# Four instead of eight projection units of the first mLSTM head inside the sample attention

## The chip, the cores and the metric

The kernel runs on 1 core of one Trainium2 chip. The metric is the device time of one execution in microseconds, the median of several runs; lower is better. Engines are named as the profile names them: PE (TensorE's matmuls), PEld (its weight loads), DVE (VectorE), ACT (ScalarE), POOL (GpSimd) and SP (SyncE, which issues most DMAs here).

## What is computed

One step of a hybrid decoder layer for a prompt of 2048 tokens and a sample group of 8 sequences with 8 new tokens each. The input projection feeds five mLSTM heads and six attention heads; then come an output projection and a feed-forward block. Two parts matter here: the attention of the sample group over its cached keys and values, and the q and k inputs of the mLSTM heads, which are projected, pass a causal convolution over four taps and a SiLU.

```python
a = rms_norm(x, g_mix_pre)
z = a @ w_in
...
qk, new_conv = causal_conv(qk_pre, conv_buf, w_conv)
qk = jax.nn.silu(qk)
q_m = qk[..., :D_M].reshape(B, T, H_M, HD_M)
k_m = qk[..., D_M:].reshape(B, T, H_M, HD_M) * (HD_M ** -0.5)
...
k_all = jnp.concatenate([kv_past[:, :, 0].astype(k_a.dtype), k_a], axis=1)
v_all = jnp.concatenate([kv_past[:, :, 1].astype(v_a.dtype), v_a], axis=1)
h_a = dilated_attention_sample(q_a, k_all, v_all, slopes)
```

## The kernel before

The program runs in stages, each a block in which every engine has its own list of instructions, in order; semaphores tie the lists together, and all engines meet at the end of a stage. The change touches two stages: `stage_sample_and_gates` (the sample attention, with the gates of the mLSTM beside it, about 413 to 520 us of the span) and the start of `stage_mlstm` behind it. Every order in them is written out by hand; there is no scheduler.

**Units.** For one mLSTM head, `HeadUnits` computes the projected, convolved q and k in 10 units: 5 of q, then 5 of k. Of each five, four take 512 prompt tokens and the last one the 64 sample tokens. A unit is 24 matmuls on PE (8 row tiles of the weights times three products of split halves, lines 119 to 121) into one PSUM bank. ACT then copies it out (`keep_unit`, lines 1040 to 1051; its last copy makes the first tap), DVE adds the other taps (`convolve`, line 1098), ACT makes a tanh (`tanh_unit`, line 1058), DVE the product (`silu`, line 1107). Weights come in four blocks per head (0: q, 1: k, 2 and 3: v and output gate), 512 KB each, loaded by SP (`weights`, line 1002) into two buffers in turn; ACT makes the high halves (line 1032), DVE the low ones (line 1065).

**The sample attention.** The function `attend(b, ...)` exists once per engine and runs for the sequences b = 0 to 7. On PE it makes the scores of sequence b+1 (line 1326), now and then a small turn for the gates, a unit of the first mLSTM head, the turned output rows of b-1 (line 1333), the turned probabilities of b (line 1369), and then in three parts the weighing of values (line 1343) between the turnings of the keys of b+2 (line 1314). On DVE: masking the scores of b+1 (line 1506), the convolution of unit b-1, the normalising of b+1, the product of unit b-2, work for the gates, copies of new and turned keys (lines 1498 and 1492). On ACT: the exponential of b+1 (line 1411), the tanh of unit b-1, the copies of the turned probabilities (lines 1449 and 1450), copies of turned keys, the copies of unit b, the splitting of weights, the copy of the weighed rows (line 1461). `FIRST_UNITS` says how many units of the first head run here; they have a PSUM bank of their own. `W_LOADS` and `W_SPLITS` say behind which sequence weights 1 to 3 are loaded and split. At the end ACT and DVE write the output's halves (lines 1439 and 1689).

**The mLSTM stage.** For each head the remaining units run first, into two banks in turn, then the rows of v and of the output gate, then 16 chunks. For the first head this begins with unit `FIRST_UNITS`. Ahead of the first chunk DVE adds a mask to u (128x2048, broadcast from DRAM) and clears the state; PE's product with the state (line 1876) waits for that.

Of the kernel before, what the change touches and what calls it, by code (L numbers as in the profile page):

```python
# [955 lines left out]
        engine.wait_ge(sem, value)  # L956


FIRST_UNITS = 8


class HeadUnits:
# [25 lines left out]
    def bank(self, h, i):  # L988

        if h == 0 and i < FIRST_UNITS:  # L990
            return self.first_bank
        return self.banks[(h * (self.n_units + self.n_all) + i) % 2]

    def tab(self, h, i):

        return self.g.table[:, h, :] if h == 0 and i < FIRST_UNITS else self.head_tab[h % 2]

# [113 lines left out]
def stage_sample_and_gates(nc, g, sems, units):  # L1111
# [3 lines left out]
    with ExitStack() as ctx:  # L1115
# [64 lines left out]
        ps_tok = [ps_big[0][:, q * GATE_SEGS:(q + 1) * GATE_SEGS] for q in range(TAB_SIZE)]  # L1180
        ps_tok_s = ps_big[0][0:NSAMP, TAB_SIZE * GATE_SEGS:TAB_SIZE * GATE_SEGS + P]
        ps_decay, ps_decay_s = ps_big[1][:, 0:GATE_SEGS], ps_big[1][:, GATE_SEGS:GATE_SEGS + H_M * DEC_BATCH]
        W_LOADS = {2: 1, 3: 2, 5: 3}
        W_SPLITS = {3: 1, 5: 2, 7: 3}

        def own_tokens(mix_a, rows, pair, b0, b1):

# [12 lines left out]
        with nc.Block() as block:  # L1200
# [53 lines left out]
            def _(pe):  # L1254
# [92 lines left out]
                def attend(b, slot, nth, more):  # L1347
# [7 lines left out]
                    if b == 6:  # L1355
                        turn_tokens()
                        turn_s_tokens()
                        spread_decays()
                    units.unit(pe, 0, b)
                    hold(o_kept, b)  # L1360
                    if 1 <= b <= O_FIRST:
                        turn_rows(b - 1, 1 - slot)
# [33 lines left out]
                    turn_k(1, 1, 0, pair)  # L1396
                batches(attend)
                turn_rows(DEC_BATCH - 1, (DEC_BATCH - 1) % 2)

            @block.scalar  # L1400
            def _(act):
# [40 lines left out]
                def attend(b, slot, nth, more):  # L1442
                    if more:
                        exponential(b + 1, 1 - slot)
                    if b:
                        units.tanh_unit(act, 0, b - 1)
                    act.wait_ge(p_turned, b + 1)
                    new = CACHE_TILES * Q_TILES
                    nc.scalar.activation(p_t[slot][:, 0:new], ps_p[:, 0:new], ACT.Copy)
                    nc.scalar.activation(p_t[slot][0:DEC_SEQ, new:], ps_new, ACT.Copy).then_inc(p_kept, 1)  # L1450
                    if more == 2:
                        keep_k(b + 2, slot, [0])
                    units.keep_unit(act, 0, b)
                    if more == 2:
                        keep_k(b + 2, slot, range(1, PAIRS))
                    if b in W_SPLITS:
                        units.split_high(act, 0, W_SPLITS[b])
                    act.wait_ge(o_ready, b + 1)
                    if b >= 2:
                        act.wait_ge(o_turned, b - 1)  # L1460
                    nc.scalar.activation(o_rows[slot][:, :], ps_p[0:Q_TILES, 0:P], ACT.Copy).then_inc(o_kept, 1)
                    if b == 2:
                        token_values()
                    if b == 3:
                        act.wait_ge(decay_log, 1)
                        nc.scalar.activation(decay_row[:, :], decay_row[:, :], ACT.Exp).then_inc(decay_exp, 1)
                        act.wait_ge(s_decay_log, 1)
                        nc.scalar.activation(decay_s[:, :], decay_s[:, :], ACT.Exp).then_inc(s_decay_exp, 1)
                    if b == 4:
                        sample_values()  # L1470
                    if b == DEC_BATCH - 1:
                        keep_outputs(0)
# [9 lines left out]
                batches(attend)  # L1482

                keep_outputs(1)

            @block.vector
            def _(dve):
# [143 lines left out]
                def attend(b, slot, nth, more):  # L1631
# [3 lines left out]
                        keep_ends()  # L1635
                    if b == 2:
                        keep_columns()
                    if b:
                        units.convolve(dve, 0, b - 1)
                    if more:  # L1640
                        normalise(b + 1, 1 - slot)
                    if b >= 2:
                        units.silu(dve, 0, b - 2)
                    if b == 0:
                        running_sum()
                        running_maximum()
# [52 lines left out]
def stage_mlstm(nc, g, sems, units):  # L1699
# [5 lines left out]
    with ExitStack() as ctx:  # L1705
# [67 lines left out]
        with nc.Block() as block:  # L1773
            @block.sync
            def _(sp):
# [5 lines left out]
                for h in heads:  # L1781
# [6 lines left out]
                    sp.dma_start(u[:, :], g.u_dram[h:h + 1, :].to_broadcast([P, SEQ])).then_inc(u_in, 16)  # L1788
                    if h:
                        units.weights(sp, h, 2)  # L1790
                        units.weights(sp, h, 3)
                    after(sp, exp_done_s, h)
                    sp.dma_start(u_s[:, :], g.u_sample_dram[h:h + 1, :].to_broadcast([NSAMP, NSAMP])).then_inc(us_in, 16)
                    after(sp, c_store, h * 16)
# [2177 lines left out]
```

## Time and profile before

| | us |
|---|---|
| median of 3 runs | 2525.51 |
| the runs | 2525.02, 2525.51, 2534.6 |
| the profiled execution | 2526.61 |
| its span, first to last instruction | 2524.8 |
| PE busy in it | 2429.8 (96%) |

The span is what the trace covers; the profiled execution's own time is 1.8 us longer. In the rows below, times are microseconds from the start of the span. A row of the timeline gives start, duration, engine, line, operation, what is written and read, the tile, the count, and in brackets how long the engine was idle before it and what ended that.

### The profile page before, as it was taken

How to read it: one execution, taken by the hardware profiler on the slowest of the kernel's cores; microseconds unless marked ns; L12 is line 12 of the kernel's file. 1: busy time of each engine (PE TensorE's matmuls, PEld its weight loads, DVE VectorE, ACT ScalarE, POOL GpSimd, SP SyncE). 2: the span in 40 equal slices, each digit the busy share in tenths (PEclk: the TensorE clock that was granted, in tenths of full speed). 3: DMA queues.
4: the chain of work that ended last, by engine and by line, in shares of the span. 5: the costliest groups of instructions: out<-in, count | busy, mean ns of one | idle time of the engine just before them, and what ended most of it. 6: DMA issues, size and time to landing. Idle time of an engine off the chain costs nothing.

```text
span 2524.8 us, 45764 instructions
## 1 busy us (share of the span) xinstructions
PE 2429.8 (96%) x16691; PEld 1402.8 (56%) x16904; DVE 1558.1 (62%) x3694; ACT 1118.2 (44%) x2667; POOL 324.2 (13%) x699
## 2 busy tenths in 40 slices
PE   6999998989999999899999999999999999999998
PEld 4557775567859586645544444444444444444444
DVE  6757886556767667677798755555655773122323
ACT  5438996544546454533365433333333452111211
POOL 1002221011112121212100112222200000000202
PEclk9999999999999999999999999999999999999999
DMA  6431346611111111153333443444422445444655
GB/s 226 138 108 51 106 116 177 196 45 36 36 53 38 50 37 62 63 182 132 117 101 97 121 138 122 132 136 129 144 82 72 117 134 186 164 143 151 178 165 119
DMA packets 275779, 290.16 MB, mean 115 GB/s; under 512 B 15853, under 2 KB 236078, under 8 KB 274150
## 3 DMA queue, kind: packets, MB, share of 16 engines
q1 hardware_dynamic: 265334, 253.42, 32.3%
q0 software_dynamic: 10224, 33.82, 5.0%
q8 instruction: 136, 2.23, 0.4%
q14 instruction: 85, 0.70, 0.1%
HBM read 192.21 MB, written 94.97 MB: 114 GB/s over the span
## 4 chain that ended last, share of the span: by engine, by line
PE 53%; DVE 3%; issue 1%; ACT 1%; DMA 0%; POOL 0%; DVEq 0%; POOLq 0%; ACTq 0%
PE f_bank L3155 8%; PE f_bank L3156 7%; PE f_bank L3154 7%; PE f_bank L121 4%; PE f_bank L120 4%; PE f_bank L119 4%; PE f_banks_then_turned L3155 2%; PE f_banks_then_turned L3154 2%; PE f_banks_then_turned L3156 2%; PE f_bank_gate L120 1%; PE f_bank_gate L121 1%; PE f_bank_gate L119 1%; PE f_bank_up L119 1%; PE f_bank_up L120 1%; PE f_bank_up L121 1%; PE o_ps_y L119 1%
## 5 line engine op out<-in xcount | busy, mean ns | idle before, releaser
L119 PE MATMUL m_ps_then_y<-keys_then_head_then_ffn,act 128*128 128x256 bf16 x640 | 175.6, 274 | 0.3 <-ACT z_then_patterns L1048 0.3
L120 PE MATMUL m_ps_then_y<-keys_then_head_then_ffn,act 128*128 128x256 bf16 x640 | 175.5, 274 | 0.0
L121 PE MATMUL m_ps_then_y<-keys_then_head_then_ffn,act 128*128 128x256 bf16 x640 | 175.5, 274 | 0.0
L3156 PE MATMUL f_bank<-act,keys_then_head_then_ffn 128*128 128x512 bf16 x395 | 149.7, 379 | 0.9
L3154 PE MATMUL f_bank<-act,keys_then_head_then_ffn 128*128 128x512 bf16 x384 | 145.5, 379 | 0.9 <-DVE z_then_patterns L3600 0.6
L3155 PE MATMUL f_bank<-act,keys_then_head_then_ffn 128*128 128x512 bf16 x382 | 144.8, 379 | 0.8
L3498 DVE TENSOR_TENSOR keys_then_head_then_ffn<-keys_then_head_then_ffn 128x512 bf16<-128x512 f32 x150 | 100.4, 686 | 45.2 <-ACT keys_then_head_then_ffn L3278 44.4
L3155 PE MATMUL f_bank<-mix_m_lo_then_tokens,keys_then_head_then_ffn 128*128 128x512 bf16 x320 | 121.3, 379 | 1.1 <-issue 0.2
L3156 PE MATMUL f_bank<-mix_m_hi_then_tokens,keys_then_head_then_ffn 128*128 128x512 bf16 x320 | 121.3, 379 | 0.0
L1098 DVE SCALAR_TENSOR_TENSOR keys_then_head_then_ffn<-z_then_patterns,m_hd,keys_then_head_then_ffn 128x512 f32<-128x512 f32 x99 | 74.4, 751 | 70.3 <-ACT keys_then_head_then_ffn L1051 68.0
L693 ACT ACTIVATE a_probs<-a_probs,a_low 128x256 f32<-128x256 f32 (+1 forms) x288 | 115.1, 466 | 5.4 <-DVE a_low L876 4.5
L3154 PE MATMUL f_bank<-mix_m_hi_then_tokens,keys_then_head_then_ffn 128*128 128x512 bf16 x302 | 114.5, 379 | 0.2 <-issue 0.2
L120 PE MATMUL m_ps_then_y<-act,keys_then_head_then_ffn 128*128 128x512 bf16 (+1 forms) x336 | 107.9, 341 | 5.1 <-PEq L95 4.2
L121 PE MATMUL m_ps_then_y<-act,keys_then_head_then_ffn 128*128 128x512 bf16 (+1 forms) x332 | 105.9, 340 | 0.0
L3278 ACT ACTIVATE keys_then_head_then_ffn<-keys_then_head_then_ffn 128x512 bf16<-128x512 f32 x150 | 92.8, 620 | 23.8 <-PE f_bank L3156 14.4
L119 PE MATMUL m_ps_then_y<-act,keys_then_head_then_ffn 128*128 128x512 bf16 (+1 forms) x319 | 101.4, 339 | 0.9 <-ACT z_then_patterns L1048 0.7
L888 DVE TENSOR_TENSOR a_pt_lo<-a_ps_t,a_pt_hi 128x512 bf16<-128x512 f32 (+1 forms) x120 | 78.7, 657 | 33.2 <-ACT a_pt_hi L703 31.4
L3476 POOL TENSOR_SCALAR z_then_patterns<-z_then_patterns 128x1 f32<-128x1 f32 (+1 forms) x17 | 8.5, 500 | 649.3 <-ACT z_then_patterns L3368 649.1
L876 DVE CUSTOM_DVE_ANT_0 a_probs<-a_ps_s,m_w_raw 128x256 f32<-128x256 f32 (+1 forms) x288 | 91.0, 360 | 0.7
L3341 ACT ACTIVATE keys_then_head_then_ffn<-keys_then_head_then_ffn 128x512 f32<-128x512 f32 x43 | 27.1, 630 | 140.9 <-DVE keys_then_head_then_ffn L3606 140.9
L3355 ACT ACTIVATE mix_m_hi_then_tokens<-u_then_w_out_then_tokens 128x512 bf16<-128x512 f32 x44 | 26.6, 625 | 135.2 <-DMA u_then_w_out_then_tokens<-down_sums 92.7
L3155 PE MATMUL f_banks_then_turned<-act,keys_then_head_then_ffn 128*128 128x512 bf16 x216 | 81.9, 379 | 0.1
(749 smaller groups left out, 7015.8 us busy)
## 6 DMA issues: line engine op xcount, KB each, us to landing
m_w_raw<-in_w_gate SPq DMA_DIRECT2D x30, 512.0 KB, 3.9
keys_then_head_then_ffn<-in_w_up SPq DMA_DIRECT2D x30, 512.0 KB, 4.0
f_t_then_hidden<-hidden_blocks SPq DMA_DIRECT2D x18, 704.0 KB, 5.5
keys_then_head_then_ffn<-hidden_blocks SPq DMA_DIRECT2D x18, 704.0 KB, 5.4
hidden_blocks<-keys_then_head_then_ffn SPq DMA_DIRECT2D x44, 256.0 KB, 2.9
hidden_blocks<-mix_m_hi_then_tokens SPq DMA_DIRECT2D x44, 256.0 KB, 2.6
hidden_blocks<-mix_m_lo_then_tokens SPq DMA_DIRECT2D x44, 256.0 KB, 2.8
act<-in_w_down POOLq DMA_DIRECT2D x22, 512.0 KB, 5.5
```

What stands on the lines that cost most here:

```text
L119: pe.matmul(out, w_hi, x_hi, start=first, stop=False, skip_group_check=in_parts)
L120: pe.matmul(out, w_hi, x_lo, start=False, stop=False, skip_group_check=in_parts)
L121: return pe.matmul(out, w_lo, x_hi, start=False, stop=last, skip_group_check=in_parts)
L693: last = nc.scalar.activation(here, here, ACT.Exp, bias=low[:, u % LOWS, j:j + 1], scale=-1.0)
L876: last = nc.vector.tensor_tensor_reduce(probs[u % PROBS][:, at:at + n], ps_s[u % 2][:, at:at + n], bias[k % 2][:, a, off:off + n], -1.0, 3e38,
L888: nc.vector.tensor_tensor(pt_lo[u % PT][:, 0:n], ps_t[u % TURNED][:, 0:n], pt_hi[u % PT][:, 0:n], ALU.subtract).then_inc(p_done, 1)
L1098: ins = self.nc.vector.scalar_tensor_tensor(out, src, w, out, ALU.mult, ALU.add)
L3154: nc.tensor.matmul(bank[:, :], high, t_hi[q][j][:, kt, :], start=first and kt == 0, stop=False, skip_group_check=True)
L3155: nc.tensor.matmul(bank[:, :], high, t_lo[q][j][:, kt, :], start=False, stop=False, skip_group_check=True)
L3156: mm = nc.tensor.matmul(bank[:, :], low, t_hi[q][j][:, kt, :], start=False, stop=kt == HK - 1, skip_group_check=True)
L3278: nc.scalar.activation(w_hi[j][k % 2], w_from[j], ACT.Copy).then_inc(w_high, 1)
L3498: nc.vector.tensor_tensor(w_lo[j][k % 2], w_from[j], w_hi[j][k % 2], ALU.subtract).then_inc(w_low, 1)
```

## The change

Four units, not eight, run in the sample attention. Units 0, 1 and 2 run in the sequences 1, 3 and 5, unit 3 behind the turned rows of the last sequence. Units 4 to 9 run in the mLSTM stage (before: 8 and 9). Convolution and tanh of a unit run in the sequence after it, its product one later still; for units 2 and 3 what is left of that runs in the mLSTM stage. Weights 1 and 2 are loaded in sequences 3 and 5 and split in 6 and 7; weights 3 are loaded and split in the mLSTM stage.

```diff
-FIRST_UNITS = 8
+FIRST_UNITS = 4
...
-        W_LOADS = {2: 1, 3: 2, 5: 3}
-        W_SPLITS = {3: 1, 5: 2, 7: 3}
+        UNIT_AT = {1: 0, 3: 1, 5: 2}
+        W_LOADS = {3: 1, 5: 2}
+        W_SPLITS = {6: 1, 7: 2}
...
-                    units.unit(pe, 0, b)
+                    if b in UNIT_AT:
+                        units.unit(pe, 0, UNIT_AT[b])
...
                 turn_rows(DEC_BATCH - 1, (DEC_BATCH - 1) % 2)
+                units.unit(pe, 0, FIRST_UNITS - 1)
...
-                    if b:
-                        units.tanh_unit(act, 0, b - 1)
+                    if b - 1 in UNIT_AT:
+                        units.tanh_unit(act, 0, UNIT_AT[b - 1])
...
-                    units.keep_unit(act, 0, b)
+                    if b in UNIT_AT:
+                        units.keep_unit(act, 0, UNIT_AT[b])
...
                 keep_outputs(1)
+                units.keep_unit(act, 0, FIRST_UNITS - 1)
...
-                    if b:
-                        units.convolve(dve, 0, b - 1)
+                    if b - 1 in UNIT_AT:
+                        units.convolve(dve, 0, UNIT_AT[b - 1])
...
-                    if b >= 2:
-                        units.silu(dve, 0, b - 2)
+                    if b in (3, 5):
+                        units.silu(dve, 0, UNIT_AT[b] - 1)
...
                     if h:
                         units.weights(sp, h, 2)
-                        units.weights(sp, h, 3)
+                    units.weights(sp, h, 3)
```

On PE in sequence 2, before: the scores of sequence 3 (`s_ps_s`), the turned columns of the gates (`s_ps_small`), then the 24 matmuls of unit 2 (`s_ps_unit`), of which four are shown.

```order
L1326 MATMUL s_ps_s<-s_k,gain_then_q_pairs 32x512 x3
L1326 MATMUL s_ps_s<-s_k,gain_then_q_pairs 32x264 x3
L1281 MATMUL s_ps_small<-ident,g_turn_row 80x1 x2
L119 MATMUL s_ps_unit<-act,keys_then_head_then_ffn 128x512
L120 MATMUL s_ps_unit<-act,keys_then_head_then_ffn 128x512
L121 MATMUL s_ps_unit<-act,keys_then_head_then_ffn 128x512
L119 MATMUL s_ps_unit<-act,keys_then_head_then_ffn 128x512
```

The same place on PE now: behind the columns follow at once the turned rows of sequence 1 (`s_ps_o`), the turned probabilities of sequence 2, the first turned keys of sequence 4 and the weighing of values.

```order
L1327 MATMUL s_ps_s<-s_k,gain_then_q_pairs 32x512 x3
L1327 MATMUL s_ps_s<-s_k,gain_then_q_pairs 32x264 x3
L1282 MATMUL s_ps_small<-ident,g_turn_row 80x1 x2
L1334 MATMUL s_ps_o<-ident,keys_then_head_then_ffn 128x80
L1371 MATMUL s_ps_p<-ident,s_probs 128x80 x6
L1371 MATMUL s_ps_o<-ident,s_probs 8x80
L1315 MATMUL s_ps_big<-ident,w_q_then_keys 128x128 x4
L1315 MATMUL s_ps_small<-ident,w_q_then_keys 128x128 x2
L1344 MATMUL s_ps_p<-rows_then_v_then_values,s_p_t 16x128 x6
```

The unit that stood between scores and turned probabilities is gone from sequences 0, 2, 4, 6 and 7.

On ACT at the seam of the two stages, before: the last rows of the sample attention (line 1439), two branches, then the copies of unit 8 (L1047 to L1051), the tanh of unit 7 (L1058) and the copy of unit 9 (L1040).

```order
L1461 ACTIVATE keys_then_head_then_ffn<-s_ps_p 80x128
L1439 ACTIVATE k_new_then_mix_s<-s_ps_o 64x40 x6
L1439 ACTIVATE k_new_then_mix_s<-s_ps_s 64x24 x6
L1200 UNCONDITIONAL_BRANCH
L1994 UNCONDITIONAL_BRANCH
L1047 ACTIVATE z_then_patterns<-z_then_patterns 128x3
L1048 ACTIVATE z_then_patterns<-m_ps_then_y 128x512
L1051 ACTIVATE keys_then_head_then_ffn<-z_then_patterns,m_hd 128x512
L1058 ACTIVATE keys_then_head_then_ffn<-keys_then_head_then_ffn 128x512
L1040 ACTIVATE keys_then_head_then_ffn<-m_ps_then_y 128x8x8
```

The same place on ACT now:

```order
L1442 ACTIVATE k_new_then_mix_s<-s_ps_s 64x24 x6
L1047 ACTIVATE z_then_patterns<-z_then_patterns 128x3
L1048 ACTIVATE z_then_patterns<-s_ps_unit 128x512
L1051 ACTIVATE keys_then_head_then_ffn<-z_then_patterns,table 128x512
L1201 UNCONDITIONAL_BRANCH
L1999 UNCONDITIONAL_BRANCH
L1040 ACTIVATE keys_then_head_then_ffn<-m_ps_then_y 128x8x8
L1058 ACTIVATE keys_then_head_then_ffn<-keys_then_head_then_ffn 128x512
L1032 ACTIVATE keys_then_head_then_ffn<-keys_then_head_then_ffn 128x2x128 x4
L1044 ACTIVATE z_then_patterns<-keys_then_head_then_ffn 128x3
L1048 ACTIVATE z_then_patterns<-m_ps_then_y 128x512
```

The copies of unit 3 now end ACT's list in the sample attention, and the mLSTM's begins with unit 4's copy, unit 3's tanh and the splitting of weights 3, ahead of unit 5's copies.

## Rows read from the trace of the kernel before

**Rows 1.** The page's first part: busy us, share of the span, instructions.

```profile
PE 2429.8 (96%) x16691; PEld 1402.8 (56%) x16904; DVE 1558.1 (62%) x3694; ACT 1118.2 (44%) x2667; POOL 324.2 (13%) x699
```

**Rows 2.** Windows: length, busy us of PE, PEld, DVE, ACT, POOL; clock, DMA share, GB/s.

```profile
450.00:455.00 5.00, 4.84 (x30) 2.23 (x26) 4.20 (x11) 1.67 (x3) 0.00 (x0) 1.00 0.91 290
...
475.00:480.00 5.00, 2.24 (x28) 1.50 (x26) 4.46 (x11) 2.82 (x7) 0.00 (x0) 0.89 1.00 296
...
535.00:540.00 5.00, 5.00 (x25) 3.83 (x24) 2.91 (x14) 1.46 (x6) 0.00 (x0) 0.50 0.00 0
```

**Rows 3.** Timeline of PE: the scores that open sequences 0 to 6.

```profile
425.62 1.50 PE L1326 MATMUL s_ps_s<-s_k,gain_then_q_pairs 128*32 128x512 f32 x12 [0.69 <-ACT s_k L1407]
...
437.26 1.50 PE L1326 MATMUL s_ps_s<-s_k,gain_then_q_pairs 128*32 128x512 f32 x12
...
449.10 1.50 PE L1326 MATMUL s_ps_s<-s_k,gain_then_q_pairs 128*32 128x512 f32 x12
...
460.98 1.50 PE L1326 MATMUL s_ps_s<-s_k,gain_then_q_pairs 128*32 128x512 f32 x12
...
472.70 1.50 PE L1326 MATMUL s_ps_s<-s_k,gain_then_q_pairs 128*32 128x512 f32 x12
...
484.08 1.50 PE L1326 MATMUL s_ps_s<-s_k,gain_then_q_pairs 128*32 128x512 f32 x12
...
495.80 1.50 PE L1326 MATMUL s_ps_s<-s_k,gain_then_q_pairs 128*32 128x512 f32 x12
```

**Rows 4.** Timeline of PE: second and last matmul of unit 2.

```profile
450.93 0.38 PE L120 MATMUL s_ps_unit<-act,keys_then_head_then_ffn 128*128 128x512 bf16 x1 [0.16 <-issue]
...
455.68 0.38 PE L121 MATMUL s_ps_unit<-act,keys_then_head_then_ffn 128*128 128x512 bf16 x1
```

**Rows 5.** Timelines of PE in sequence 2, and of DVE, ACT, PE in 4.

```profile
457.38 0.62 PE L1343 MATMUL s_ps_p<-rows_then_v_then_values,s_p_t 128*16 128x128 f32 x12
...
458.43 0.38 PE L1314 MATMUL s_ps_small<-ident,w_q_then_keys 128*128 128x128 f32 x2
...
475.41 2.32 DVE L1098 SCALAR_TENSOR_TENSOR keys_then_head_then_ffn<-z_then_patterns,table,keys_then_head_then_ffn 128x512 f32<-128x512 f32 x3
...
477.76 0.63 ACT L1058 ACTIVATE keys_then_head_then_ffn<-keys_then_head_then_ffn 128x512 f32<-128x512 f32 x1 [1.20 <-DVE keys_then_head_then_ffn L1098]
478.30 0.55 ACT L1449 ACTIVATE s_p_t<-s_ps_p 128x480 f32<-128x480 f32 x1
...
479.01 1.05 PE L1343 MATMUL s_ps_p<-rows_then_v_then_values,s_p_t 128*16 128x128 f32 x12 [2.76 <-ACT s_p_t L1450]
```

**Rows 6.** Timelines of PE ahead of sequence 0, and of ACT and DVE in it.

```profile
424.49 0.44 PE L1314 MATMUL s_ps_small<-ident,x_then_q_st_then_keys 128*128 128x128 f32 x2 [1.53 <-DVE s_k L1492]
...
428.58 0.94 ACT L1411 ACTIVATE s_probs<-s_probs,s_low 80x776 f32<-80x776 f32 x1 [1.80 <-DVE s_low L1506]
...
431.89 0.14 DVE L1498 COPY s_k<-k_new_then_mix_s 128x24 f32<-128x24 f32 x1
```

**Rows 7.** Timelines at the end of the sample attention and the mLSTM's start.

```profile
511.89 0.58 PE L1369 MATMUL s_ps_p<-ident,s_probs 80*128 80x80 f32 x6
...
513.31 1.50 PE L1343 MATMUL s_ps_p<-s_v,s_p_t 128*16 128x128 f32 x36 [0.63 <-ACT s_p_t L1450]
...
517.56 0.77 DVE L1689 TENSOR_TENSOR k_new_then_mix_s<-s_ps_s,k_new_then_mix_s 64x24 bf16<-64x24 f32 x6
...
520.46 0.63 PE L120 MATMUL m_ps_then_y<-act,keys_then_head_then_ffn 128*128 128x512 bf16 x1 [4.15 <-PEq L95]
...
526.59 0.38 PE L121 MATMUL m_ps_then_y<-act,keys_then_head_then_ffn 128*128 128x512 bf16 x1
...
527.99 0.72 ACT L1051 ACTIVATE keys_then_head_then_ffn<-z_then_patterns,m_hd 128x512 f32<-128x512 f32 x1
```

**Rows 8.** PE's wait ahead of the first chunk; DMA issues, KB, us to landing.

```profile
534.17 0.80 PE L1876 MATMUL m_ps_i<-states_then_x,keys_then_head_then_ffn 128*128 128x129 f32 x2 [2.96 <-DVE states_then_x L2380]
...
keys_then_head_then_ffn<-in_w_in SPq DMA_DIRECT2D x3, 512.0 KB, 7.1
```

## The prediction

> **What bounds the kernel now.** I read the page's first part, then windows of 5 us over the sample attention, then TensorE's (PE's) timeline from one sequence's scores to the next, and where PE waited, ACT's and DVE's. PE is busy 96% of the span [rows 1]; what the change costs is therefore PE time that is not covered by work. In the sample attention PE is busy 4.84 of 5 us at clock 1.00 in a stretch with a full unit, but 2.24 of 5 us in the stretch of sequence 4, whose unit has only 64 of 512 columns [rows 2]. The eight sequences are a pipeline: PE makes the scores of sequence b+1, then a unit, then turns the probabilities of b, weighs values and turns the keys of b+2. From scores to scores it takes 11.64 us (sequence 0), 11.88 (2), 11.38 (4) and 11.72 (5) [rows 3]. A full unit takes 24 matmuls at (455.68 - 450.93)/22 = 0.216 us, 5.18 us [rows 4]; the short one has an eighth of the columns, some 0.7 us.
>
> Sequence 4 is the key: it has almost no unit, yet is only 0.5 us shorter than sequence 2. What ends last there is not PE but a chain that starts with the scores at 472.70: DVE masks them and from 475.41 convolves unit 3 (2.32 us), ACT's tanh waits for that until 477.76, and only behind the tanh in ACT's queue come the copies of the turned probabilities, 478.30, for which PE waits 2.76 us until 479.01 [rows 5]. That is 6.31 us after the scores. PE then needs 484.08 - 479.01 = 5.07 us to the next scores, against 460.98 - 457.38 = 3.60 in sequence 2 for the same instructions [rows 3, 5]: after the wait it runs at half clock (mean 0.89 in that window [rows 2]), which costs 1.47 us.
>
> **The change part by part.** Units 0, 1, 2 go to sequences 1, 3, 5, unit 3 behind the last turned row, units 4 to 7 into the mLSTM stage. The sum is of differences, against the profiled execution (2526.61 us, span 2524.8), which lies 1.1 us over the median 2525.51.
>
> *Sequences 1, 3, 5* keep a full unit and lose convolution and tanh. PE sets their pace, so they stay as they are: 0.
>
> *Sequence 0* loses unit 0. ACT's exponential of the next scores starts at 428.58, 0.94 us and its read-out; the copies behind it take 479.01 - 478.30 = 0.7 us, so values could be weighed at about 430.3, and 3.60 later the next scores would start. But DVE stands against that: its gate sums follow the normalising and last up to the copy of the new keys, 431.89 to 432.03 [rows 6]. Then it copies the first keys' small part (0.42 us, an ordinary copy of 128x256), for which PE's second turning of keys waits with its last two tiles until 432.45. From that point to the next scores sequence 2 took 460.98 - 458.43 = 2.55 us [rows 3, 5]. So 435.0 instead of 437.26: -2.25 us. The idle stretch is about 1.5 us; after one of 1.53 us at 424.49 the next scores ran with the same 1.50 us as later ones, so no half clock is charged [rows 3, 6].
>
> *Sequences 2 and 4* now have convolution and tanh of the unit before them and no unit: the chain of sequence 4. Both get 6.31 + 5.07 = 11.38 us: -0.5 for sequence 2, 0 for sequence 4, although 5.18 us and 0.7 us of PE work are taken out. Bounds: 6.31 + 3.60 = 9.9 if the clock stays up, and 1.5 us more each if the half clock lasts twice as long, as around 535 to 540 us (0.50 throughout [rows 2], after a wait of 2.96 us [rows 8]). I take the row that has the same chain.
>
> *Sequences 6 and 7 and the end.* Before, from the scores at 495.80 to the mLSTM's first matmul at 520.03 (one half-clock pitch of 0.43 ahead of the recorded 520.46): 24.23 us [rows 3, 7]. Now: weighing starts 6.31 after the scores (same chain, unit 2's tanh); its 42 matmuls take 1.8 us at full clock, 3.4 at half, which I take since PE has then waited about as long as in sequence 4; 0.4 until ACT has copied the weighed rows, which nothing hides any more; 513.31 - 511.89 = 1.42 from the turned probabilities to weighing sequence 7; 2.2 until the last rows are turned (1.8 of weighing, 0.3 of ACT's copy, 0.1; if ACT's splitting of weights 2, 1.3 us and queued ahead of that copy, ends later than the weighing, up to 0.5 more); 0.15 and 5.18 for unit 3; 1.9 for ACT's copies of it (from 526.59 + 0.21, the end of a unit, to 527.99 + 0.72); and 520.03 - 518.33 = 1.70 from the last engine's end to the next stage [rows 7]. Sum 22.65: -1.6 us. Before, DVE's last subtractions at 517.56 closed the stage; now ACT's copies of unit 3 do, and PE idles some 3.5 us behind the unit instead of 4.15.
>
> *The mLSTM's start* gets units 4 to 7: 0.7 + 3 x 5.18 = +16.25 us. Per unit ACT has 1.9 us of copies and 0.6 of tanh and DVE 2.3 of convolution and some 0.7 of product [rows 5, 7], under 5.18, so PE sets the pace, and nothing covers it. From unit 8 on the order is the old one: copies, convolution, the addition over u and the cleared state, for which PE waits 2.96 us at 534.17 [rows 8]; that wait stays. The half clock at the entry stays too.
>
> *Weights.* Weights 1 and 2 are loaded one sequence or two later, behind the values in SP's queue, and split in sequences 6 and 7; nobody waits for them before the mLSTM. Weights 3 (512 KB) are now issued in the mLSTM on SP behind the 1 MB of u, and ahead of u_s and the state: some 2.7 us after the stage's start. Such a load took 7.1 us to land beside others [rows 8], so it lands about 9.8 us in; ACT's splitting of it (1.3) is queued ahead of unit 5's copies, for which unit 7 on PE waits, due 12.6 us in. With 0.8 for the copies that is 11.9: 0, with 0.7 us to spare; a landing 3 us later would cost 2.
>
> Sum: -2.25 - 0.5 - 0 - 1.6 + 16.25 = **+11.9 us**: 2537.4 on the median, 2538.5 for an execution like the profiled one.
>
> [...]
>
> **Rivals.** *The clock stays up.* In sequences 2, 4 and 6 PE's wait need not end in half clock: a wait of 1.53 us didn't, one of 2.76 did [rows 5, 6]. Then 1.5, 1.5 and 1.6 fall away, and at most 1.6 at the mLSTM's entry: 2531 to 2533. Against it: in sequence 4 PE waited 2.76 us with the short unit still ahead of the wait, and without it waits up to 0.7 longer. *The half clock lasts longer.* After 534.17 PE stayed at half clock past 540 [rows 2, 8], about 6 us instead of 3.4. If it does so behind each of the three waits, a part of it falls on the full units of sequences 3 and 5, and each costs 1.5 more: 2542. It decides the side: from +0.7 us on, the change is slower by over 0.5%. *Weights 3 land late* at the mLSTM's start: 2539 to 2540. *The four units are covered after all.* The mLSTM's first chunk has a wait of 2.96 us and some 3 us of half clock [rows 8]; were the u addition to run beside the added units, and the clock to stay up, both could go and with the first rival the time would be about 2525, not slower. Against it: DVE's addition over u stands behind the convolution of unit 8 in program order in both.
>
> **How the numbers follow.** Forecast 0.52, clock stays up 0.16, longer half clock 0.24, late weights 0.05, covered 0.03. The measurement tells about 0.5%, 12.6 us, from no change: 2538.1. The forecast lies just under it, so three tenths of its case fall over it; with the second and third rival that is 0.16 + 0.24 + 0.03, some 0.43 slower. Faster by 12.6 us is out of reach of every case but a mishap in my reading: 0.02. Same: 0.55. The range goes from the low end of the first rival to the second: 2531.5 to 2542. Predicted 2537.5.
>
> **What would show it.** From scores to scores: sequence 0 some 9.4 us, 1, 3 and 5 unchanged, 2 and 4 some 11.4 with PE waiting 2.5 to 3.5 us for ACT's copies behind the tanh; the mLSTM's first matmul about 4.3 us earlier; its unit 8 ending 11.9 us later than at 526.8; the wait of 2.96 us still there. I am wrong if sequences 2 and 4 take under 10.5 us or over 12.5, if ACT waits for weights 3 so long that PE stops between units 6 and 7, or if later stages move.

## The result, and the profile after

The changed kernel takes 2540.6 us in the median of 10 runs (2538.2 to 2544.2), the kernel before 2526.6 us beside it (10 runs, 2525.0 to 2534.6): 14.0 us more, ratio 1.0048 with a 95% interval of 1.0037 to 1.0059. That is slower, since the interval lies above 1. The prediction set half a per cent as its bound of "the same": the ratio lies just under it, the difference of the medians (14.0 against 12.6 us) just over. The prediction was 2537.5 us, 3.1 us under the measured time; its range, 2531.5 to 2542, holds it.

The profiled execution of the changed kernel took 2541.34 us, its span is 2539.5. The page's first part answers [rows 1]:

```profile
PE 2439.7 (96%) x16693; PEld 1405.1 (55%) x16904; DVE 1555.9 (61%) x3694; ACT 1118.6 (44%) x2667; POOL 323.4 (13%) x699
```

PE does the same instructions and is busy 9.9 us longer: work that takes longer at half clock (the mean granted clock of the span is 0.986, before 0.990). The other 4.8 us of the 14.7 that the span grew are waiting. The windows of 5 us (columns as in [rows 2]; the third figure from the right is the granted clock) show where:

```profile
425.00:430.00 5.00, 4.05 (x28) 2.29 (x25) 3.09 (x10) 2.45 (x8) 0.00 (x0) 0.66 0.92 276
430.00:435.00 5.00, 4.04 (x36) 2.62 (x36) 2.43 (x10) 0.98 (x2) 0.00 (x0) 0.70 0.02 5
...
450.00:455.00 5.00, 1.87 (x25) 1.22 (x23) 4.75 (x17) 2.71 (x6) 0.00 (x0) 1.00 1.02 307
455.00:460.00 5.00, 5.00 (x45) 2.87 (x48) 1.36 (x5) 1.38 (x4) 0.00 (x0) 0.66 0.79 224
...
475.00:480.00 5.00, 2.29 (x18) 1.61 (x18) 2.60 (x7) 1.94 (x6) 0.00 (x0) 0.63 1.05 315
480.00:485.00 5.00, 5.00 (x50) 2.61 (x48) 0.85 (x2) 2.23 (x6) 0.00 (x0) 0.68 0.48 124
...
500.00:505.00 5.00, 3.23 (x42) 1.88 (x42) 3.45 (x14) 2.42 (x7) 0.00 (x0) 0.52 0.41 145
505.00:510.00 5.00, 4.12 (x48) 2.99 (x45) 1.43 (x4) 2.17 (x7) 0.00 (x0) 0.50 0.01 3
```

Each stretch without a full unit now has a wait of PE and half clock in or behind it. Before, only that of sequence 4 did: from 425 to 515 us its two windows (0.89 in [rows 2] and 0.77 behind it) are the only ones under 1.00.

PE's timeline, with the scores that open the sequences (answering [rows 3]), the waits in them, the mLSTM's first matmul and its first chunk (answering [rows 7, 8]):

```profile
424.59 2.33 PE L1327 MATMUL s_ps_s<-s_k,gain_then_q_pairs 128*32 128x512 f32 x12 [0.69 <-ACT s_k L1410]
...
429.96 0.62 PE L1344 MATMUL s_ps_p<-rows_then_v_then_values,s_p_t 128*16 128x128 f32 x12 [0.95 <-ACT s_p_t L1453]
...
432.13 0.69 PE L1315 MATMUL s_ps_small<-ident,w_q_then_keys 128*128 128x128 f32 x2 [0.96 <-DVE s_k L1497]
...
436.14 1.51 PE L1327 MATMUL s_ps_s<-s_k,gain_then_q_pairs 128*32 128x512 f32 x12
...
447.98 1.50 PE L1327 MATMUL s_ps_s<-s_k,gain_then_q_pairs 128*32 128x512 f32 x12
...
454.36 0.62 PE L1344 MATMUL s_ps_p<-rows_then_v_then_values,s_p_t 128*16 128x128 f32 x12 [2.59 <-ACT s_p_t L1453]
...
459.69 1.50 PE L1327 MATMUL s_ps_s<-s_k,gain_then_q_pairs 128*32 128x512 f32 x12
...
471.41 1.50 PE L1327 MATMUL s_ps_s<-s_k,gain_then_q_pairs 128*32 128x512 f32 x12
...
477.71 1.05 PE L1344 MATMUL s_ps_p<-rows_then_v_then_values,s_p_t 128*16 128x128 f32 x12 [3.44 <-ACT s_p_t L1453]
...
483.74 1.51 PE L1327 MATMUL s_ps_s<-s_k,gain_then_q_pairs 128*32 128x512 f32 x12
...
495.46 1.51 PE L1327 MATMUL s_ps_s<-s_k,gain_then_q_pairs 128*32 128x512 f32 x12
...
501.77 2.75 PE L1344 MATMUL s_ps_p<-rows_then_v_then_values,s_p_t 128*16 128x128 f32 x36 [3.07 <-ACT s_p_t L1453]
...
507.41 2.75 PE L1344 MATMUL s_ps_p<-s_v,s_p_t 128*16 128x128 f32 x36 [0.50 <-ACT s_p_t L1453]
...
519.85 0.19 PE L119 MATMUL m_ps_then_y<-act,keys_then_head_then_ffn 128*128 128x64 bf16 x1 [3.34 <-PEq L95]
...
542.74 0.38 PE L121 MATMUL m_ps_then_y<-act,keys_then_head_then_ffn 128*128 128x512 bf16 x1
...
550.06 0.49 PE L1881 MATMUL m_ps_i<-states_then_x,keys_then_head_then_ffn 128*128 128x129 f32 x2 [2.96 <-DVE states_then_x L2385]
```

Differences of these starts against those of before, beside the prediction's terms:

| stretch | before | after | predicted |
|---|---|---|---|
| sequence 0 | 11.64 | 11.55 | 9.4 |
| sequences 1, 3, 5 | 11.84, 11.72, 11.72 | 11.84, 11.72, 11.72 | the same |
| sequence 2 | 11.88 | 11.71 | 11.4 |
| sequence 4 | 11.38 | 12.33 | 11.4 |
| scores of 7 (495.46) to the mLSTM's first matmul | 24.23 | 24.39 | 22.65 |
| from there to the last matmul of unit 8 | 6.56 | 22.89 | +16.25 |
| from there to the first chunk's product | 7.58 | 7.32 | the same |

The four units cost what was said (+16.33). What their removal should have paid back, 4.35 us, came out as 0.85 us lost: -0.09, -0.17, +0.95, +0.16. The rest is -1.03 ahead of sequence 0, -0.26 up to the first chunk and -1.2 behind it, where the half clock lasted some 3 us less than in [rows 2]; together 14.7.

The chain that ends last in sequence 4 is the one that the prediction named. DVE's and ACT's timelines:

```profile
474.12 2.32 DVE L1098 SCALAR_TENSOR_TENSOR keys_then_head_then_ffn<-z_then_patterns,table,keys_then_head_then_ffn 128x512 f32<-128x512 f32 x3
...
476.47 0.63 ACT L1058 ACTIVATE keys_then_head_then_ffn<-keys_then_head_then_ffn 128x512 f32<-128x512 f32 x1 [1.20 <-DVE keys_then_head_then_ffn L1098]
477.00 0.55 ACT L1452 ACTIVATE s_p_t<-s_ps_p 128x480 f32<-128x480 f32 x1
```

Convolution, tanh, copies: PE weighs 477.71 - 471.41 = 6.30 us after the scores (6.38 in sequence 2, 6.31 behind 495.46; 6.31 predicted). Only what comes behind the wait is longer.

### The profile page after: what moved, and what is told of

Same layout as the page of the kernel before. It is cut to its first block, busy times and chain, and to the rows that moved or that the text cites. A ratio compares the mean times of both kernels' runs of the same rounds, so it can differ in the third digit from the quotient of the medians.

```text
span 2539.5 us, 45766 instructions
## 1 busy us (share of the span) xinstructions
PE 2439.7 (96%) x16693; PEld 1405.1 (55%) x16904; DVE 1555.9 (61%) x3694; ACT 1118.6 (44%) x2667; POOL 323.4 (13%) x699
## 4 chain that ended last, share of the span: by engine, by line
PE 53%; DVE 3%; issue 1%; ACT 1%; DMA 0%; POOL 0%; DVEq 0%; POOLq 0%; ACTq 0%
PE f_bank L3160 8%; PE f_bank L3161 7%; PE f_bank L3159 7%; PE f_bank L121 4%; PE f_bank L120 4%; PE f_bank L119 4%; PE f_banks_then_turned L3160 2%; PE f_banks_then_turned L3159 2%; PE f_banks_then_turned L3161 2%; PE f_bank_gate L120 1%; PE f_bank_gate L121 1%; PE f_bank_gate L119 1%; PE f_bank_up L119 1%; PE f_bank_up L120 1%; PE f_bank_up L121 1%; PE m_ps_then_y L119 1%
## 5 line engine op out<-in xcount | busy, mean ns | idle before, releaser
L1098 DVE SCALAR_TENSOR_TENSOR keys_then_head_then_ffn<-z_then_patterns,m_hd,keys_then_head_then_ffn 128x512 f32<-128x512 f32 x108 | 81.2, 752 | 71.2 <-ACT keys_then_head_then_ffn L1051 68.6
L120 PE MATMUL m_ps_then_y<-act,keys_then_head_then_ffn 128*128 128x512 bf16 (+1 forms) x367 | 117.7, 341 | 0.9
L119 PE MATMUL m_ps_then_y<-act,keys_then_head_then_ffn 128*128 128x512 bf16 (+1 forms) x352 | 111.8, 339 | 4.5 <-PEq L95 3.3
L121 PE MATMUL m_ps_then_y<-act,keys_then_head_then_ffn 128*128 128x512 bf16 (+1 forms) x363 | 115.4, 340 | 0.1
```

The lines of the kernel that those rows point to most:

```text
L119: pe.matmul(out, w_hi, x_hi, start=first, stop=False, skip_group_check=in_parts)
L120: pe.matmul(out, w_hi, x_lo, start=False, stop=False, skip_group_check=in_parts)
L121: return pe.matmul(out, w_lo, x_hi, start=False, stop=last, skip_group_check=in_parts)
L1098: ins = self.nc.vector.scalar_tensor_tensor(out, src, w, out, ALU.mult, ALU.add)
```

## The experiments

All ratios are against runs of the kernel before on the same chip; lengths are from scores to scores in the profiled execution.

**The matmuls of four units put back, without their followers.** 24 matmuls once more in sequences 0, 2, 6 and 7 of the changed kernel (`again` makes a unit's matmuls into its bank without telling the other engines).

```diff
                         units.unit(pe, 0, UNIT_AT[b])
+                    elif b != 4:
+                        units.again(pe, 0, {0: 0, 2: 1, 6: 3, 7: 3}[b])
```

> The changed kernel, with the matmuls of one more full unit (24, an old result made once more and not used) in each of the sequences 0, 2, 6 and 7, where a unit stood before: 20.7 us of added PE work. If a sequence without a unit is bound by the chain scores, masking, convolution, tanh, copies and by the half clock behind PE's wait, most of it is free: sequences 0 and 2 take 11.6 to 11.9 us as before, and the time rises by 1 to 5 us over the changed kernel's. If PE's work bounds these sequences, or the waits come from late keys and values, the time rises by 15 to 20.7 us.

2548.3 us, ratio 1.0079 (1.0064 to 1.0094): 7.6 us over the changed kernel again (below), more than the 1 to 5 expected and far from 15. 20.7 us of PE work was added. The trace places 4.8 us of it in the stage: sequences 0, 2, 4 took 11.97, 11.88, 12.41 (+0.42, +0.17, +0.08), and the stretch from the last scores to the mLSTM 28.54 (+4.15, for two units of 10.4). So in sequences 0 and 2 PE's work is nearly free: with the unit PE's work sets their length, without it the chain behind the scores and the half clock do, and the two come out nearly alike. The other 2.8 us of the median aren't placed: the profiled execution is the slowest of the six, the scores of its sequence 0 come 2.3 us later (426.87), and behind the first chunk, where the edit changes nothing, five of its windows of 50 us that the changed kernel passes at full clock have half clock in them.

**PE kept busy in the waits.** Matmuls of no use ahead of each wait for the copies of the turned probabilities: 6, 11, 13, 13 and 2 in sequences 0, 2, 4, 6 and 7 (`fill` makes that many of 128x512 into the units' bank).

```diff
+        WARM = {0: (0, 6), 2: (1, 11), 4: (2, 13), 6: (3, 13), 7: (3, 2)}
...
+                    if b in WARM:
+                        units.fill(pe, *WARM[b])
                     hold(p_kept, b + 1)
```

> The changed kernel, with unused matmuls of 128x512 put where PE waits: 6, 11, 13, 13 and 2 in sequences 0, 2, 4, 6 and 7 (45 of 0.216 us, 9.7 us of added PE work). If the half clock behind the waits is what made the sequences longer than the sum (sequence 0 at 11.55, 4 at 12.33 us), the clock stays at 1.00, sequences 2 and 4 take 9.9 to 10.3 us, sequence 0 some 9.4, and the time falls by 4 to 8 us below the changed kernel's, although PE has more to do. If the clock follows from the chip and not from the wait, the time stays or rises by up to 9.7.

2535.5 us, ratio 1.0033 (1.0021 to 1.0045), 5.2 us under the unchanged one again, with 9.7 us more of PE work. PE's timeline:

```profile
424.95 1.50 PE L1335 MATMUL s_ps_s<-s_k,gain_then_q_pairs 128*32 128x512 f32 x12 [0.69 <-ACT s_k L1420]
...
434.37 1.50 PE L1335 MATMUL s_ps_s<-s_k,gain_then_q_pairs 128*32 128x512 f32 x12
...
446.21 1.50 PE L1335 MATMUL s_ps_s<-s_k,gain_then_q_pairs 128*32 128x512 f32 x12
...
452.59 0.62 PE L1352 MATMUL s_ps_p<-rows_then_v_then_values,s_p_t 128*16 128x128 f32 x12 [0.21 <-ACT s_p_t L1463]
...
456.41 1.51 PE L1335 MATMUL s_ps_s<-s_k,gain_then_q_pairs 128*32 128x512 f32 x12
...
468.13 1.50 PE L1335 MATMUL s_ps_s<-s_k,gain_then_q_pairs 128*32 128x512 f32 x12
...
474.44 0.62 PE L1352 MATMUL s_ps_p<-rows_then_v_then_values,s_p_t 128*16 128x128 f32 x12 [0.64 <-ACT s_p_t L1463]
...
478.05 1.50 PE L1335 MATMUL s_ps_s<-s_k,gain_then_q_pairs 128*32 128x512 f32 x12
...
489.76 1.50 PE L1335 MATMUL s_ps_s<-s_k,gain_then_q_pairs 128*32 128x512 f32 x12
...
510.78 0.19 PE L119 MATMUL m_ps_then_y<-act,keys_then_head_then_ffn 128*128 128x64 bf16 x1 [3.34 <-PEq L95]
```

and two of its windows:

```profile
455.00:460.00 5.00, 4.84 (x45) 2.21 (x45) 1.61 (x5) 2.41 (x6) 0.00 (x0) 1.00 1.05 271
...
475.00:480.00 5.00, 4.84 (x59) 2.75 (x58) 1.24 (x3) 2.23 (x6) 0.00 (x0) 1.00 0.82 236
```

The weighing starts as late as before it (6.38 and 6.31 us after the scores), the clock is 1.00 throughout the stage, and sequences 0, 2, 4 take 9.42, 10.20, 9.92 us, the end 21.02. The chain is the same, the clock is the difference: about 2, 1.5, 2.4 and 3.4 us of it in the changed kernel's profiled execution.

**The added units alone.** The kernel before, with the matmuls of a short and three full units once more ahead of unit 8 in the mLSTM stage.

```diff
+                        if h == 0 and i == FIRST_UNITS:
+                            for made in range(4, 8):
+                                units.again(pe, made)
                         units.unit(pe, h, i)
```

> The kernel before, with the matmuls of one short and three full units more (with weights 1, into the banks of units 8 and 9, unused) ahead of unit 8 at the mLSTM's start. If nothing covers units there, it takes 16.2 us more than before. If a part of the entry hides them (the transfer of u, its addition, the wait of 2.96 us), it is less by that part. If the loss of the change comes from late weights 3, this kernel, which loads them early, takes under 12 us more.

2545.8 us, ratio 1.0079 (1.0058 to 1.0099). From the mLSTM's first matmul to the last of unit 8 it takes 22.72 us, +16.2: nothing covers a unit there. The last part of the 18.8 us by which the median rose is not in that stretch.

**The changed kernel once more**, for what an execution differs by itself.

> The changed kernel once more, beside the others on the same chip: 1.0048 of before (1.0037 to 1.0059). In the trace the sequences 2 and 4 stay between 11.2 and 12.4 us; how long the half clock lasts behind each wait changes from execution to execution, so sequence 0 lies between 9.4 and 11.6.

2540.7 us, ratio 1.0051 (1.0036 to 1.0066). The medians agree within 0.2 us, the profiled executions don't: sequences 0, 2, 4 took 9.92, 11.49 and 11.43 us here, 11.55, 11.71 and 12.33 above, with the same instructions. The end took 24.39 in both. PE's timeline of sequence 0 here:

```profile
424.92 1.50 PE L1327 MATMUL s_ps_s<-s_k,gain_then_q_pairs 128*32 128x512 f32 x12 [0.69 <-ACT s_k L1410]
...
429.54 1.05 PE L1344 MATMUL s_ps_p<-rows_then_v_then_values,s_p_t 128*16 128x128 f32 x12 [1.83 <-ACT s_p_t L1453]
...
434.84 1.50 PE L1327 MATMUL s_ps_s<-s_k,gain_then_q_pairs 128*32 128x512 f32 x12
```

The scores run at full clock here (1.50 us, above 2.33), and half clock comes only behind the wait (1.05 us for what takes 0.62).

**The tanh behind the copies.** In the changed kernel ACT copies the turned probabilities first and makes the tanh afterwards, which takes DVE's convolution out of the chain.

```diff
-                    if b - 1 in UNIT_AT:
-                        units.tanh_unit(act, 0, UNIT_AT[b - 1])
                     act.wait_ge(p_turned, b + 1)
...
                         keep_k(b + 2, slot, [0])
+                    if b - 1 in UNIT_AT:
+                        units.tanh_unit(act, 0, UNIT_AT[b - 1])
```

> The changed kernel, with ACT's tanh moved behind the copies of the turned probabilities and of the first turned keys. If the tanh ahead of these copies is what ends last in sequences 2, 4 and 6, PE's wait there shrinks from 2.6 to 3.4 us to about 1, each of 2 and 4 takes 8.5 to 10 us, and the time falls by 5 to 10 us below the changed kernel's. If something else ends last there (keys or values in transit, PE's own work), it stays within 1.5 us.

2536.7 us, ratio 1.0040 (1.0026 to 1.0054): 4 us under the medians of the changed kernel, by the ratios 2 to 3 us with intervals that overlap, and less than the 5 to 10 expected. The end took 20.62 (-3.8), sequences 2 and 4 10.99 and 10.34, not under 10. But two sequences with a full unit grew, 1 to 12.24 and 3 to 12.45. In sequence 1 that is the rest of a half clock begun in sequence 0, where the edit changes nothing; sequences 2 and 3 together took 23.44 us, as long as without the edit (23.43). PE's timeline around the scores that open sequence 3:

```profile
454.55 0.44 PE L1315 MATMUL s_ps_small<-ident,w_q_then_keys 128*128 128x128 f32 x2 [1.90 <-DVE s_k L1497]
...
457.95 2.24 PE L1327 MATMUL s_ps_s<-s_k,gain_then_q_pairs 128*32 128x512 f32 x12
```

The wait now is for DVE's copy of turned keys, queued behind the convolution; the half clock behind it starts later and reaches into the next sequence (2.24 us for scores of 1.50). In sequences 2 and 3 the chain moved to the next engine, and the clock's loss with it.

**Unit 3 in sequence 7** instead of behind the stage's last turned rows.

```diff
-        UNIT_AT = {1: 0, 3: 1, 5: 2}
+        UNIT_AT = {1: 0, 3: 1, 5: 2, 7: 3}
...
-                units.unit(pe, 0, FIRST_UNITS - 1)
...
-                units.keep_unit(act, 0, FIRST_UNITS - 1)
```

> The changed kernel, with unit 3 in sequence 7 ahead of its turned probabilities instead of behind the last turned rows. If the place behind the stage covers a part of the unit by the stage's end, the time rises by 1 to 4 us; if ACT's copies of the unit at the stage's end cost as much as they cover, it stays or falls.

2541.1 us, ratio 1.0054 (1.0040 to 1.0068): no difference. To the mLSTM's first matmul 23.91 us, from there to the end of unit 8 23.47, together 47.38 against 47.28. The place behind the last rows hides no more of the unit than the waits of sequence 7 do.

**Weights 3 loaded early**, in sequence 7.

```diff
-        W_LOADS = {3: 1, 5: 2}
+        W_LOADS = {3: 1, 5: 2, 7: 3}
...
-                    units.weights(sp, h, 3)
+                        units.weights(sp, h, 3)
```

> The changed kernel, with weights 3 loaded in sequence 7 of the sample attention instead of the mLSTM's start. If PE never waits for them, as the sum says, the time stays within 1 us of the changed kernel's; if their late landing (ACT waited 5.26 us for them) holds the units up, it falls by 2 to 5.

2544.5 us, ratio 1.0068 (1.0054 to 1.0081). From the mLSTM's first matmul to the last of unit 8 it took 22.89 us, to the hundredth what it took with the late load. In the trace the late weights cost nothing. That the median is 3.9 us higher isn't explained by this; in the profiled execution sequence 2 took 12.45 and the stage's first scores came 1.6 us later.

**Does the tanh's place help the kernel before?** It has the wait in sequence 4 alone, and the tanh was moved there alone.

```diff
-                    if b:
+                    early = b and b != 4
+                    if early:
                         units.tanh_unit(act, 0, b - 1)
...
+                    if b and not early:
+                        units.tanh_unit(act, 0, b - 1)
                     units.keep_unit(act, 0, b)
```

> The kernel before, with ACT's tanh behind the copies of the turned probabilities in sequence 4 alone, the only one whose unit is short. By the chain theory sequence 4 falls from 11.38 to some 9 us and the time by 2 to 3 us; if the tanh is not what ends last there, it stays.

2529.5 us, ratio 1.0001 (0.9992 to 1.0010). The expected gain isn't there. Sequence 4 took 10.87 instead of 11.38 in its trace (9.52 and 10.94 in the two versions below that have this edit too), and sequence 0, whose code is that of before, 13.28 instead of 11.64.

**One unit more, not four fewer.** The kernel before with unit 8 behind the last turned rows, and what of units 6 to 8 follows on ACT and DVE ahead of the stage's end.

```diff
-FIRST_UNITS = 8
+FIRST_UNITS = 9
...
                 turn_rows(DEC_BATCH - 1, (DEC_BATCH - 1) % 2)
+                units.unit(pe, 0, FIRST_UNITS - 1)
...
```

> The kernel before, with nine units in the sample attention: unit 8 behind the last turned rows, where the changed kernel has its unit 3. PE idled 4.15 us there. If the stage's end covers units as in the changed kernel, where a unit there added about 2 us to the stage, the time falls by 2 to 4 us below before; if ACT's copies and DVE's convolution of unit 7, which also move ahead of the stage's end, cost as much, it stays.

2531.2 us, ratio 1.0007 (0.9997 to 1.0016). PE's timeline:

```profile
497.11 1.50 PE L1326 MATMUL s_ps_s<-s_k,gain_then_q_pairs 128*32 128x512 f32 x12
...
526.14 0.21 PE L119 MATMUL m_ps_then_y<-act,keys_then_head_then_ffn 128*128 128x64 bf16 x1 [3.34 <-PEq L95]
...
535.27 0.71 PE L1881 MATMUL m_ps_i<-states_then_x,keys_then_head_then_ffn 128*128 128x129 f32 x2 [2.42 <-DVE states_then_x L2385]
```

The end took 29.03 us, 4.80 more than before; sequence 0, unchanged, took 13.28; and from the mLSTM's first matmul to the chunk's product 9.13 instead of 14.14, 5.01 less. The expected gain isn't there. PE still waits 3.34 us behind the unit (4.15 in [rows 7], some 0.43 of which is a matmul that the record lacks): the unit moves the end of the stage instead of filling the wait, because ACT's copies of it follow.

**Both of these together.**

> Both edits on the kernel before: nine units, the ninth behind the last turned rows, and the tanh behind the copies in sequence 4. The two touch different places, so their gains add: 4 to 7 us below before (2520 to 2522.5). If the half clock at the mLSTM's start takes the gain back, under 2.

2529.6 us, ratio 1.0008 (0.9998 to 1.0019). Its product of the first chunk came at 530.36, 3.8 us ahead of [rows 8], of which 2.5 were there already at the scores that open sequence 0 (423.09), ahead of both edits; its span is 1.1 us longer than that of before all the same. Windows of 50 us show where that went, first in this kernel,

```profile
600.00:650.00 50.00, 49.46 (x306) 27.92 (x309) 35.92 (x90) 22.18 (x63) 4.01 (x7) 0.97 0.09 24
...
700.00:750.00 50.00, 49.38 (x307) 27.40 (x311) 30.17 (x80) 19.41 (x55) 4.52 (x10) 0.93 0.18 56
```

then in the kernel before, at the same work:

```profile
600.00:650.00 50.00, 49.45 (x305) 27.28 (x307) 34.79 (x77) 21.99 (x58) 4.01 (x7) 1.00 0.09 24
...
700.00:750.00 50.00, 49.55 (x338) 29.23 (x342) 32.32 (x89) 21.24 (x61) 5.44 (x13) 1.00 0.19 56
```

Half clock in the middle of the mLSTM, where PE is busy 99% of the time and nothing was changed.

**The kernel before with three waits filled:** 11 matmuls of no use ahead of the short unit, 10 behind the last turned rows, 12 ahead of the first chunk's wait for the state.

```diff
+                    if b == 4:
+                        units.fill(pe, 4, 11)
                     units.unit(pe, 0, b)
...
                 turn_rows(DEC_BATCH - 1, (DEC_BATCH - 1) % 2)
+                units.fill(pe, 8, 10)
...
+                    if t == 0 and h == 0:
+                        for j in range(12):
+                            nc.tensor.matmul(ps_i[:, :], w_hi[:, j % KT, 0, :], g.act_hi[:, j % KT, 0:CHUNK],
+                                             start=j == 0, stop=j == 11)
                     pe.wait_ge(state_done, h * (TILES + 1) + t + 1)
```

> The kernel before with matmuls of no use in three waits of TensorE: 11 ahead of the short unit of sequence 4, 10 behind the last turned rows, 12 in the mLSTM's first chunk ahead of its wait for the state (0.216 us each; nothing is left out). If the clock follows from waits, sequence 4 takes some 9.9 us instead of 11.4, the first mLSTM unit runs at full clock or for a shorter stretch at half, and the stretch of half clock behind 534 is gone or halved: 3 to 6 us less in the trace, 2521 to 2524 as a median. If half clock falls at other places of the same execution as often as it is kept away here, the median stays within 2 us of before.

2525.6 us against 2528.3 of before, ratio 0.9987 (0.9975 to 1.0000). Its fastest run took 2517.1, that of before 2523.7. PE's timeline:

```profile
477.92 0.62 PE L1350 MATMUL s_ps_p<-rows_then_v_then_values,s_p_t 128*16 128x128 f32 x12 [0.39 <-ACT s_p_t L1460]
...
517.63 0.38 PE L119 MATMUL m_ps_then_y<-act,keys_then_head_then_ffn 128*128 128x512 bf16 x1 [1.72 <-PEq L95]
...
530.17 0.49 PE L1890 MATMUL m_ps_i<-states_then_x,keys_then_head_then_ffn 128*128 128x129 f32 x2 [0.37 <-DVE states_then_x L2394]
```

and two windows, one at the first chunk and one far behind it:

```profile
530.00:535.00 5.00, 4.83 (x44) 4.45 (x45) 4.39 (x22) 3.33 (x13) 0.41 (x2) 1.00 0.02 3
...
610.00:615.00 5.00, 4.93 (x18) 2.22 (x20) 2.40 (x6) 0.00 (x0) 0.00 (x0) 0.66 0.00 0
```

All three waits are shorter (0.39, 1.72 and 0.37 us), the clock is 1.00 from 420 to 560 us, sequence 4 takes 9.92 us and the mLSTM's entry runs at full clock; the first chunk's product comes 4.0 us earlier than in [rows 8], 1.1 of them from ahead of sequence 0 (424.52). Then half clock follows in three windows of 50 us of the later mLSTM (0.97, 0.93 and 0.97), first at 610 to 615, and gives back most of it. The 2.7 us of the medians lie between the two cases that were expected. Of all versions this is the only one under the kernel before, by an interval that ends at no difference.

**Unit 8 behind the last rows, the late tanh in sequence 4, and the 12 matmuls ahead of the first chunk.**

> The kernel before with unit 8 behind the last turned rows, tanh behind the copies in sequence 4, and 12 matmuls of no use in the mLSTM's first chunk ahead of its wait for the state. If the gain of 3.8 us that the trace of the version without these matmuls showed up to the first chunk is real and was lost to chance afterwards: 4 to 6 us under before, 2522 to 2524. If this version meets half clock in the later mLSTM as a rule: the same time as before, with the loss at the same places (600 to 650, 700 to 750, 800 to 850 us).

2527.9 us, ratio 1.0001 (0.9990 to 1.0012). Its trace shows full clock from 600 to 650 and from 700 to 750 us, so the loss that the version without the 12 matmuls had there need not come with these edits. But sequence 0 begins 1.5 us later than before (427.09) and took 13.28 us, and the gain is gone again.

## Why the prediction was right, and where its steps were not

*The four units.* Right: +16.33 us for +16.25, and the experiment with them alone gives +16.2. The wait of 2.96 us ahead of the first chunk stayed, at the same length (550.06).

*Weights 3.* Right, 0: the early load changes the stretch by 0.00 us. This rival falls.

*Sequences 1, 3, 5.* Right, to the hundredth.

*Sequence 0, the step that failed.* "The idle stretch is about 1.5 us; after one of 1.53 us at 424.49 the next scores ran with the same 1.50 us as later ones, so no half clock is charged." In the changed kernel the same wait ahead of it (1.54) was followed by scores of 2.33 us, and the sequence by waits of 0.95 and 0.96; clock 0.66 and 0.70 in the two windows. So -0.09 came out for -2.25. The same kernel again took 9.92, with half clock only behind its wait for the copies; the three versions whose edits lie behind this sequence (tanh late, unit 3 in 7, weights 3 early) took 11.39, 11.55 and 11.29. With the waits filled it took 9.42: without half clock the working (9.4) holds. The kernel before meets half clock there as well: of the seven traces with its code in sequence 0, four show 11.64 or 11.65 us and three 13.28. The mistake was to take one execution's full clock behind a wait as a rule.

*Sequences 2 and 4.* The chain was right (6.30 to 6.38 us for 6.31), the size behind it a choice of one row: 1.47 us of half clock. In sequence 2 it was 1.51 (11.71 - 10.20), in sequence 4, where PE waited longest, 2.41 (12.33 - 9.92). The latter is 0.94 over the forecast's size, where the rival with the longer half clock put 1.5 over it, and at one of its three places. In the second execution both sequences came out as forecast (11.49 and 11.43).

*The end.* 24.39 for 22.65. The weighing of sequence 6 at half clock was charged, that of sequence 7 was not: 507.41 to 511.04 is 3.63 us where 2.2 were put, and the turned probabilities ahead of it took 0.5 more. Waits of 3.07, 0.38 and 0.50 us stand there in a row, and the windows from 500 to 510 show 0.52 and 0.50. With the waits filled the stretch took 21.02. It took 24.39 in both executions and 24.37 with weights 3 early: of the terms that were too small, this one came out the same each time.

The Trainium skill, "TensorE: Matmul & The Clock Gate", section "HAM oscillation — how this bites in real kernels", describes a matmul loop whose work per step is shorter than its wait and which starts every step at the lower clock. The sequences here are not such steps: PE worked some 9 us in each of sequences 2 and 4 and waited 2.59 and 3.44 us for the copies, and half clock followed all the same (11.71 and 12.33 us, against 10.20 and 9.92 with the waits filled).

*The sum.* The predicted +11.9 was 2.1 short of the measured +14.0, and of the profiled difference 5.2 us of half clock were missing (2.16 + 0.33 + 0.95 + 1.74), of which 1.5 are given back at and behind the first chunk and 1.0 ahead of sequence 0. The prediction put those stretches at nothing, and no run ties what they gave back to the change: so far the sum's closeness is luck. In the second execution the four stretches missed 2.4 us (0.53 + 0.11 + 0.05 + 1.74). Two of the signs named didn't come: the mLSTM's first matmul was 0.2 us earlier, not 4.3, and unit 8 ended 16.15 us later, not 11.9. The chances had 0.24 on the longer half clock; what happened lies between it and the forecast. The rival with the clock up is excluded for the kernel as it is, and is what the filled version shows: 2535.5, not 2531 to 2533; its trace has half clock elsewhere, from 600 to 650 and from 1250 to 1300 us (0.97 in both, 1.00 before). The rival in which the units are covered is excluded by the 22.89 us; its "some 3 us of half clock" at the first chunk is about the time lost, the half clock there lasted some 6 us (0.50 from 535 to 540 in [rows 2]).

Open is how much of a median's difference of 3 to 4 us between two versions is more than chance in the clock: the early load of weights 3 and the refilled version stand 3.9 and 2.8 us above what their stages show.

## What to carry to other kernels

Work of an engine that is taken out of a stage where another engine's chain ends last buys little, and here the half clock behind the longer wait took back more than that: ask of each removed instruction which wait it filled. A wait of TensorE has a second price behind it, the half clock, and no single trace gives its size: look at two executions of the same kernel.

## What the runs showed of the hardware

The half clock behaves like a draw. The changed kernel's sequence 0 took 11.55 and 9.92 us in two executions with the same instructions, and in the seven traces of kernels that have the code of before there, 11.64 or 11.65 in four and 13.28 in three. Matmuls of no use in waits made the kernel faster by 5.2 us while adding 9.7 us of work. And half clock also came where PE was recorded as busy 4.93 of 5 us, behind products of eight columns in the later mLSTM; PE's timeline there, in the version with three waits filled:

```profile
608.82 1.85 PE L1947 MATMUL m_ps_i<-keys_then_head_then_ffn,m_c_turned 128*128 128x8 f32 x16
610.74 0.52 PE L120 MATMUL m_ps_then_y<-act,keys_then_head_then_ffn 128*128 128x512 bf16 x1
```

In the kernel before the same products stand at 615.79 us, and its clock from 615 to 625 is 1.00.

Beside the last four versions the kernel before ran 45 times. The three runs with a mean granted clock of 0.984 to 0.986 took 2531.4 to 2535.2 us; those with 0.987 (7) took 2531.7 us on average, with 0.988 (9) 2529.9, with 0.989 (13) 2527.8, with 0.990 (8) 2525.6, with 0.991 (5) 2527.1. Most of what one execution of this kernel differs by from the next goes with the clock (the correlation is -0.77). The Trainium skill, "TensorE: Matmul & The Clock Gate", section "What's actually happening", says of a kernel's start that the number of slow matmuls differs from run to run of the same kernel; the traces here show the like in the middle of a span.
